# Weight splits one place ahead in the first values and in every FFN step, residual turns behind the router logits, and other moves of order in a block with experts

**Profiler page.** One profiled execution on the slowest core, in us unless ns is written; L12 is line 12 of the kernel. 1 busy time (PEld: TensorE's weight loads), 2 busy tenths in 40 slices (PEclk: granted clock), 3 DMA queues, 4 the chain that ended last, 5 costly groups with the idle time before them and its releaser, 6 DMA issues.

```text
span 1129.9 us, 17641 instructions
## 1 busy us (share of the span) xinstructions
PE 1087.6 (96%) x6992; PEld 792.8 (70%) x6992; DVE 648.0 (57%) x1312; ACT 395.9 (35%) x662; POOL 6.0 (1%) x21
## 2 busy tenths in 40 slices
PE   9989999999999899998999989999999999999995
PEld 5978778987899899998799984444444444444442
DVE  4999996756468999988899752222222222222213
ACT  5512326446364565555675321111111111111112
POOL 2000000000000000000000000000000000000000
PEclk9999999999999999999999989999999999999998
DMA  7544323544245667774533598999999999999994
GB/s 293 170 149 137 106 91 111 172 168 131 75 150 183 210 225 240 247 262 166 181 130 125 203 387 344 421 420 421 419 420 420 421 421 421 421 420 421 420 421 170
DMA packets 56835, 302.61 MB, mean 268 GB/s; under 512 B 6576, under 2 KB 7472, under 8 KB 32176
## 3 DMA queue, kind: packets, MB, share of 16 engines
q1 hardware_dynamic: 53568, 287.60, 66.1%
q10 hardware_dynamic: 3184, 13.87, 3.4%
HBM read 300.39 MB, written 1.05 MB: 267 GB/s over the span
## 4 chain that ended last, share of the span: by engine, by line
PE 76%; DVE 11%; DMA 8%; ACT 2%; issue 2%; ACTq 0%; SPq 0%; DVEq 0%
PE psum L1961 75%; DVE arena L1114 3%; DVE w_low L1114 3%; DMA arena<-in_experts 2%; DMA spare<-in_experts 2%; DMA sq<-in_experts 2%; DVE arena L1117 2%; ACT w_high L634 1%; DVE rt L1117 0%; PE psum L2630 0%; DVE h_low L1114 0%; DMA arena<-in_memT 0%; ACT arena L873 0%; DVE sq L1114 0%; DVE h L1117 0%
## 5 line engine op out<-in xcount | busy, mean ns | idle before, releaser
L1961 PE MATMUL psum<-arena 128*64 128x512 f32 (+5 forms) x1448 | 259.3, 451 | 8.2 <-DMA arena<-in_experts 2.5
L1961 PEld LDWEIGHTS psum<-arena 128*64 128x64 f32 (+2 forms) x1448 | 135.5, 162 | 133.0 <-issue 118.3
L1114 DVE TENSOR_TENSOR w_low<-ring,w_high 128x1024 fp32r<-128x1024 f32 x146 | 176.9, 1220 | 21.5 <-ACT w_high L634 21.0
L634 ACT CAST w_high<-ring 128x1024 fp32r<-128x1024 f32 x146 | 151.1, 1044 | 30.9 <-DMA ring<-in_stream 21.3
L1961 PE MATMUL psum<-h_high,w_high 128*128 128x256 f32 x528 | 151.2, 286 | 4.0 <-DVE w_low L1114 2.5
L1961 PE MATMUL psum<-h_low,w_high 128*128 128x256 f32 x528 | 148.2, 281 | 0.0
L1961 PE MATMUL psum<-h_high,w_low 128*128 128x256 f32 x528 | 148.1, 281 | 0.0
L1961 PE MATMUL psum<-y_high,w_high 128*128 128x256 f32 x480 | 135.8, 283 | 4.1 <-DVE w_low L1114 3.1
L1117 DVE SCALAR_TENSOR_TENSOR arena<-arena,psum 128x512 f32<-128x512 f32 x40 | 27.5, 687 | 192.1 <-ACT arena L1049 185.8
L1961 PE MATMUL psum<-y_low,w_high 128*128 128x256 f32 x480 | 134.4, 280 | 0.0
L1961 PE MATMUL psum<-y_high,w_low 128*128 128x256 f32 x480 | 134.4, 280 | 0.0
(11 more groups left out here) (260 smaller groups left out, 1441.1 us busy)
## 6 DMA issues: line engine op xcount, KB each, us to landing
ring<-in_stream SPq DMA_DIRECT2D x180, 512.0 KB, 3.5
arena<-in_experts SPq DMA_DIRECT2D x85, 1024.0 KB, 26.2
parts<-in_experts SPq DMA_DIRECT2D x27, 1024.0 KB, 26.4
ring<-in_experts SPq DMA_DIRECT2D x27, 1024.0 KB, 26.1
spare<-in_experts SPq DMA_DIRECT2D x16, 1024.0 KB, 26.8
x<-in_experts SPq DMA_DIRECT2D x9, 1024.0 KB, 25.7
arena<-in_experts ACTq DMA_DIRECT2D x8, 1024.0 KB, 7.0
sq<-in_experts SPq DMA_DIRECT2D x8, 1024.0 KB, 26.5
```

The lines of the kernel that those rows point to most:

```text
L634: act.copy(wh[:, high_slot(m)], ring[:, n_ % RING]).then_inc(hi_ready, 1)
L1114: return dve.tensor_tensor(o, a, b, op)
L1961: return pe.matmul(o, a, b, start=start, stop=stop, skip_group_check=True)
```

**Timings so far.**

| | before |
|---|---|
| median of 3 runs | 1130.48 us (1128.76 to 1131.59) |
| profiled execution | 1131.74 us, span 1129.9 us, granted TensorE clock 0.994 |
| TensorE busy | 1087.6 us, 96% of the span |
| VectorE busy | 648.0 us, 57% |
| ScalarE busy | 395.9 us, 35% |
| DMA | 302.61 MB, mean 268 GB/s |
| chain that ended last, by engine | TensorE 76%, VectorE 11%, DMA 8%, ScalarE 2%, issue 2% |

**Reference program.**

```python
# 256 tokens, width 1024, float32. First block:
x = x + rms_norm(merged_attention_and_ssm(rms_norm(x)) @ w_out)
x = x + rms_norm(memory_cross_attention(rms_norm(x), rms_norm(mem)))
h = rms_norm(x)
up = causal_depthwise_conv(h @ w_up, conv_w, 3) + conv_b     # 2 * 2816 wide
gate, val = split(up)
x = x + rms_norm((gelu(gate) * val) @ w_down)
# Second block:
qk, v, o, i_f, u, vg = split(rms_norm(x) @ w_in_2)
y_m = head_rms(sigmoid(o) * mlstm_chunkwise(silu(conv(qk)), v, i_f)) * g
y_g = head_rms(gelu(u) * spatial_mix(rms_norm(gelu(vg)))) * g
x = x + concat(y_m, y_g) @ w_out_2
xn = rms_norm(x)
# router: 4 groups of 8 experts, one group and 2 experts per token
out = rms_norm(x + sum_of_chosen(w_e * ((silu(xn @ w_gate[e]) * (xn @ w_up[e])) @ w_down[e]))) * final_g
```

**Change tried.** Six moves. (1) In the loop that fills the rotation table, the low parts of the k and v units are made one place sooner. (2) In the FFN, tables say at which of three places of a step a low part is made; they are written anew, so that from step 2 on each is made one place or more sooner, and ScalarE makes the high part of the first of a step at the step's start. At the end of the FFN ScalarE makes the second block's first high parts before it waits for the last hidden values. (3) In the second block, `decay_in(1)` and the low parts of some units move in VectorE's list. (4) TensorE makes the turns of x for k 0 to 3 behind all the logits instead of between them, and does 7 and 6 filler matmuls where there were 5 and 4; ScalarE copies the last two residual banks behind the router's first exponentials. (5) TensorE takes the output tiles in another order. (6) At the end ScalarE squares all four banks without waiting for VectorE's reads of them, VectorE takes three products, and the fourth is made together with its scale; the store order follows.

```diff
-LOWS = {0: (("fv", 2), ("fg", 3), ("dn", 0)), 1: (("fv", 3), ("dn", 1), ("fg", 4)), 2: (None, None, None)}
-for j in range(3, FT):
-    LOWS[j] = (("fv", j + 1) if j + 1 < FT else ("dn", FT - 3), ("dn", j - 1) if j < FT - 3 else None,
-               ("fg", j + 2) if j + 2 < FT else None)
-LOWS[FT - 2] = (("fv", FT - 1), ("dn", FT - 4), None)
-LOWS[FT - 1] = (("dn", FT - 3), ("dn", FT - 2), None)
+LOWS = {0: (("fv", 2), ("fg", 3), ("dn", 0)), 1: (("fv", 3), ("dn", 1), None),
+        2: (("fv", 4), None, ("dn", 2)), 3: (("fg", 5), None, ("fv", 5))}
+for j in range(4, FT - 3):
+    LOWS[j] = (("dn", j - 1), ("fg", j + 2), ("fv", j + 2))
+LOWS[FT - 3] = (("fg", FT - 1), ("fv", FT - 1), ("dn", FT - 4))
+LOWS[FT - 2] = (("dn", FT - 3), None, ("dn", FT - 2))
+LOWS[FT - 1] = (("dn", FT - 1), None, None)
+for j in range(2, FT):
+    HIGHS[j] = (max(UNIT_AT[unit] + 1 for unit in LOWS[j] if unit is not None), 0)
+FIRST_HIGH = {j: UNIT_AT[LOWS[j][0]] + 1 for j in range(2, FT)}
...
             for j in range(FT):
                 b = j % 3
+                if j in FIRST_HIGH:
+                    weights_high(FIRST_HIGH[j])
...
+            weights_high(UNIT_AT["v2", 2] + 1)
+            square_banks(6, "dn", lambda i: ("dn", FT - 1))
             act.wait_ge(hid_ready, FT)
             act.dma_start(mixw, dram["mixw"]).then_inc(s_par2, 16)
-            weights_high(UNIT_AT["v2", 2] + 1)
-            square_banks(6, "dn", lambda i: ("dn", FT - 1))
...
-            for i in range(3):
+            for i in range(4):
                 row_squares(i)
             residual_rows(0)
             residual_rows(1)
-            row_squares(3)
-            residual_rows(2)
-            residual_rows(3)
             act.wait_ge(rt_max, 1)
             for tt in range(TT):
                 act.activation(rsm[:, tt, 8:12], lg[:, tt, 0:NG], ACT.Exp, bias=rsm[:, tt, 0:1],
                                accum_out=rsm[:, tt, 1:2]).then_inc(rt_exp, 1)
+            residual_rows(2)
+            residual_rows(3)
...
             for i in range(4):
-                if i % 2:
-                    act.wait_ge(y_gained, i)
-                else:
-                    act.wait_ge(y_rows, n_rounds * 4 + (i + 1))
+                act.wait_ge(y_rows, n_rounds * 4 + (i + 1))
                 act.activation(scrap[:, i], ybank[i % 2][i // 2][:], ACT.Square, accum_out=tsum[:, i // 2, i % 2:i % 2 + 1]
                                ).then_inc(tok_sums, 1)
...
-                if k == 5:
-                    weights_low("v", 0)
-                if k == 6:
-                    weights_low("v", 3)
+                for key, i in {4: (("k", 3),), 5: (("v", 1),), 6: (("v", 3),)}.get(k, ()):
+                    weights_low(key, i)
...
-                for key, i in {0: (("q", 3),), 1: (("k", 0),), 2: (("k", 1),), 3: (("k", 2),), 4: (("k", 3),),
-                               5: (("v", 1),)}.get(k, ()):
+                for key, i in {0: (("q", 3),), 1: (("k", 0),), 2: (("k", 1),), 3: (("k", 2),), 4: (("v", 0),),
+                               5: (("v", 2),)}.get(k, ()):
                     weights_low(key, i)
...
             dve.wait_ge(*xb.read(("gT", 0)))
             decay_in(0)
+            decay_in(1)
             dve.wait_ge(*pb.read(("ug", 1)))
             gelu_inner(two(ug, 1), two(ugs, 1))
-            decay_in(1)
+            weights_low("qk2", 4)
...
-            for i in (1, 0, 3, 2):
-                if i % 2:
-                    dve.wait_ge(y_rows, n_rounds * 4 + (i + 1))
-                else:
-                    dve.wait_ge(tok_sums, 4 + i + 1)
+            for i in range(3):
+                dve.wait_ge(tok_sums, 4 + i + 1)
                 some = slice((i // 2) * 512, (i // 2) * 512 + 512)
                 tt_(result[:, i % 2, some], ybank[i % 2][i // 2][:], final_row[:, some], ALU.mult).then_inc(y_gained, 1)
             token_scale(4).then_inc(scales, 1)
             dve.wait_ge(scales, 9)
-            dve.wait_ge(y_gained, 4)
-            for c in range(2):
-                some = slice(c * 512, c * 512 + 512)
-                ts(result[:, 0, some], result[:, 0, some], rstd[:, 0:1], ALU.mult).then_inc(res_ready[0], 1)
+            dve.wait_ge(y_gained, 1)
+            ts(result[:, 0, 0:512], result[:, 0, 0:512], rstd[:, 0:1], ALU.mult).then_inc(res_vector, 1)
+            stt(result[:, 1, 512:D], ybank[1][1][:], rstd[:, 1:2], final_row[:, 512:D], ALU.mult, ALU.mult
+                ).then_inc(res_vector, 1)
...
-            for n_ in range(4, 6):
-                out_tiles(n_, range(0, 2))
-            for n_ in range(6):
+            out_tiles(4, range(0, 2))
+            for n_ in range(2):
+                out_tiles(n_, range(2, 4)).then_inc(used, 1)
+            out_tiles(5, range(0, 2))
+            for n_ in range(2, 6):
                 out_tiles(n_, range(2, 4)).then_inc(used, 1)
...
             for k in range(4):
                 token_logits(k)
-            for k in range(4):
-                turn(k, k == 0)
...
             ins.then_inc(lg_done, 1)
-            for k in range(4, 8):
-                turn(k, k == 4)
-            for _ in range(5):
+            for k in range(8):
+                turn(k, k % 4 == 0)
+            for _ in range(7):
                 mm(dbank[1][:, 0:P], ident[:], ones[:], True, True)
```

More of the change, by code:

```diff
@@ L398, in program @@
         silu_done = sem("silu_done")
-        y_rows, res_ready = sem("y_rows"), (sem("result_lower_ready"), sem("result_upper_ready"))
+        y_rows, res_vector, res_scalar = sem("y_rows"), sem("result_vector_ready"), sem("result_scalar_ready")
         eplan = [(("xv", i), "mem") for i in range(2)]
@@ L519, in _ @@
                         sp.dma_start(held[n % HELD], experts[n]).then_inc(expert_in[n % HELD], 16)
-            for c in range(2):
+            for tt, c in ((0, 0), (1, 0), (1, 1), (0, 1)):
                 some = slice(c * 512, c * 512 + 512)
-                for tt in range(TT):
-                    sp.wait_ge(res_ready[tt], c + 1)
-                    sp.dma_start(out[:, tt, some], result[:, tt, some]).then_inc(s_out, 16)
+                sp.wait_ge(res_scalar if tt != c else res_vector, c + 1)
+                sp.dma_start(out[:, tt, some], result[:, tt, some]).then_inc(s_out, 16)
             sp.wait_ge(s_out, 64)
@@ L1088, in _ @@
             act.wait_ge(scales, 9)
[L1089 to L1092, removed]
+            for tt, c in ((1, 0), (0, 1)):
+                some = slice(c * 512, c * 512 + 512)
+                act.wait_ge(y_gained, 2 * c + tt + 1)
+                act.mul(result[:, tt, some], result[:, tt, some], rstd[:, tt:tt + 1]).then_inc(res_scalar, 1)
         @block.vector
@@ L1573, in _ @@
             add_gained(6, "dn", "norm1", yh, yl, 16)
+            weights_low("v2", 3)
             squares_added(7)
@@ L1624, in _ @@
             gelu_twice(FT + 3, two(ug, 0), two(ugs, 0))
-            weights_low("qk2", 4)
             def decay_in(i):
@@ L1727, in _ @@
             convolved(1)
+            gated_qk(1)
             weights_low("qk2", 7)
-            gated_qk(1)
             weights_low("o2", 2)
@@ L2576, in _ @@
             mm(o[:, 2 * NE:3 * NE], ones[:], selm[:, 1], False, True).then_inc(rank_done, 1)
-            for _ in range(4):
+            for _ in range(6):
                 mm(dbank[1][:, 0:P], ident[:], ones[:], True, True)
```

**After the run.** The kernel needs nearly the same time, 0.39% less.

The changed kernel takes 1126.92 us (median; 1131.29 us before on the same chips), a ratio of 0.9961 with a 95% interval of 0.9948 to 0.9973. That is 4.4 us faster by the medians, 3.1 to 5.9 us by the interval. The forecast was 1123.5 us, 7 us faster, with a range of 1117.5 to 1128.5 us. One of the 15 runs of the changed kernel, at 1227.92 us with a granted clock of 0.847, was in a slower state and is left out of the ratio. The spans of the two profiled executions, 1129.9 and 1125.9 us, are 4.0 us apart.

A forecast was written before the change was run, and what follows sets the result against it. TensorE was taken to set the pace, with short waits for VectorE. Terms 1.5 + 2.5 + 1.5 + 1.5 + 1 = 8 us, taken as 7 as VectorE may hand some back, gave 1123.5 us, range 1117.5 to 1128.5 us.

The forecast's parts named there:

- The second block, counted as nothing: Second block: the moves in VectorE's list there were credited with nothing in the sum.
- First values, foretold as 1.5 us: First values stage: TensorE waits 3.7 us for low parts; VectorE's arithmetic stays the same in sum, so 1.5 us credited.
- 2.5 us for the early wait: Early FFN: a 2.6 us TensorE wait ends with a low part now made a step sooner, giving 2.5 us.
- 1.5 us for the end: FFN's end: low parts stand on VectorE's chain; moving them and the high parts gives about 1.5 us.
- the 127 us of unbroken TensorE work: FFN, behind the early wait: the following 127 us of TensorE work carry the 2.5 us gain on.
- the way to a slower kernel: Turns and fillers outlast the router's choice, low clock lasts longer, early high parts delay ScalarE's convolution: 1133 us; slower, chance 0.05.
- Router, foretold as 1.5 us: Before the logits: eight turns, 1.8 us, leave the stretch and fill TensorE's later 2.9 us wait; 1.5 us credited.
- a clock that stays up: Router, before the experts: less idling may keep full clock, worth up to 3 us; under an even chance, nothing credited.
- The end, foretold as 1 us: Kernel's end: four squares without waits give about 1 us.

**Why the prediction came out 2.6 us too large.**

Eight kernels have one profile each: the kernel before, the changed one, and six in which a part of the change is put back, is put in alone, or is altered. Four of them have the old FFN order and four the new one.

**Where the 4.4 us came from: the second block, the first values and the end.** With the FFN part and the router part both put back to the old order, the kernel still took 1127.95 us beside 1131.62 us (ratio 0.9958, 0.9935 to 0.9982), as much as the whole change gives (0.9961). By the traces these three are worth 2.2, 0.7 and 1.0 us, 3.9 us in all; no run separates them by its time. The prediction had credited them 0, 1.5 and 1 us.

**The second block, counted as nothing, was the largest steady gain.** Two stretches of it, from the first products to the next sums of squares and from the gate products to the router's first logits, took 12.09 and 89.15 us before and 11.27 and 87.80 us after, and in the other six profiles they were at one of these two pairs within 0.15 us, according to whether the kernel had the new second block. The first is a low part that now stands one place sooner, ahead of the sums of squares (a line of the change that the diff above leaves out):

```diff
             add_gained(6, "dn", "norm1", yh, yl, 16)
+            weights_low("v2", 3)
             squares_added(7)
```

TensorE had waited for it in the kernel before, 537 to 551 us, and no longer did in the changed one:

```profile
PE psum L1961 <- DVE w_low L1114: 0.6, 1, 0.6
```

The second is a low part that stood ahead of arithmetic that TensorE waited for. VectorE's timeline and TensorE's, before:

```profile
584.65 1.23 DVE L1114 TENSOR_TENSOR w_low<-ring,w_high 128x1024 fp32r<-128x1024 f32 x1 [1.94 <-ACT w_high L634]
585.79 0.74 DVE L1111 TENSOR_SCALAR arena<-psum,arena 128x256 f32<-128x256 f32 x2
...
586.58 1.14 PE L1961 MATMUL psum<-arena 128*64 128x128 f32 x16 [1.08 <-DVE arena L1111]
```

VectorE stood 1.94 us for ScalarE's high part, then made a low part that nothing waited for yet (unit 4 of `qk2`), and TensorE waited 1.08 us for what came after. In the changed kernel the low part stands behind that arithmetic, and TensorE went on without a wait:

```profile
584.47 1.10 PE L1958 MATMUL psum<-arena,head_sel 4*128 4x256 f32 x4
585.50 2.02 PE L1958 MATMUL psum<-arena 128*64 128x128 f32 x32
```

**First values, foretold as 1.5 us: the mechanism was right, and half of it was given back.** From the first product to the end of the loop the changed kernel gained 1.6 us, but VectorE's total had not changed, and at 114.65 us TensorE met a wait that had not been there (its waits, 50 to 120 us):

```profile
PE psum L1958 <- DVE w_low L1115: 2.2, 2, 1.7
PE psum L1958 <- DVE parts L1115: 0.8, 1, 0.8
```

Over the whole stage 173.73 us became 172.99 us, 0.7 us less. Four of the five kernels with the new order showed this within 0.06 us. In the fifth, the one with the parameter loads issued later, the stage took 173.71 us; there the clock was granted at 0.66 from 70 to 75 us, behind a wait of 1.8 us, where it was 1.00 in the changed kernel.

**FFN, foretold as 2.5 us for the early wait and 1.5 us for the end: the step that failed.** The FFN part put into the kernel before alone gave a ratio of 1.0005 (0.9988 to 1.0021), and taking it out of the change left the ratio at 0.9954 where it had been 0.9961. By the traces it breaks into three pieces.

First, the early steps became 1.9 us shorter (50.1 us with the old FFN, 48.3 us with the new one, means of four and of three profiles). The wait for the value unit was gone, but TensorE then waited 2.3 us at the next down product, because the hidden values and with them the low parts came late: ScalarE's six small parameter loads, 3.4 us of the chain, stood ahead of a tanh, as they had in the kernel before. With them issued in step 15 instead of step 3 the wait fell to 0.2 us and the stretch to 45.5 us, though the time of 1126.47 us can't be told from the 1126.92 us with them in step 3. The prediction took the low part that ended the wait for its cause and did not follow the chain one step back to the engine that held it.

Second, the end of the FFN became longer, not shorter: the last four down units took 14.4 us with the old FFN in all four profiles, whatever the distance between matmuls, and 15.0, 15.4, 17.1 and 17.4 us with the new one. By the traces, making each part one place sooner outran the weights' arrival: from 390 to 520 us ScalarE waited for the stream of weights 0.7 us in 2 waits before and 12.2 us in 13 waits in the changed kernel, and 12.4 us in 13 with the FFN part alone. No kernel was run with this end alone put back. The timelines of VectorE and ScalarE in step 19 of the changed kernel:

```profile
505.86 1.05 ACT L637 CAST w_high<-ring 128x1024 fp32r<-128x1024 f32 x1 [1.79 <-DMA ring<-in_stream]
506.94 1.23 DVE L1115 TENSOR_TENSOR w_low<-ring,w_high 128x1024 fp32r<-128x1024 f32 x1 [0.96 <-ACT w_high L637]
507.87 1.05 ACT L637 CAST w_high<-ring 128x1024 fp32r<-128x1024 f32 x1 [0.97 <-DMA ring<-in_stream]
509.35 0.42 DVE L1118 SCALAR_TENSOR_TENSOR arena<-arena 128x256 f32<-128x256 f32 x1 [1.19 <-ACT arena L890]
...
519.85 0.68 DVE L1115 TENSOR_TENSOR arena<-psum,rb 128x512 f32<-128x512 f32 x1
```

ScalarE waited 1.79 and 0.97 us for units on their way from HBM, VectorE waited 0.96 and 1.19 us for ScalarE behind them, and in an order that is fixed the step's own arithmetic waited with them. The prediction had named high parts at the step's start that delay ScalarE only as the way to a slower kernel. The last step began at 519.85 us; before, it had begun here:

```profile
517.32 0.68 DVE L1114 TENSOR_TENSOR arena<-psum,rb 128x512 f32<-128x512 f32 x1
```

TensorE then waited 2.37 us in one piece for the last hidden values, where it had waited 0.82 and 0.54 us. In the three executions in which that stretch was longest (15.4, 17.1 and 17.4 us) the clock was also granted at 0.81, 0.66 and 0.81 from 525 to 530 us, in or behind that wait, so part of their time is the low level of 1.2 GHz instead of 2.4 GHz.

Third, the prediction took the 127 us of unbroken TensorE work in the middle as fixed. It is not. The same matmuls stood 117.3, 118.7 or 120.0 ns apart, at a full granted clock and with TensorE always busy. From the fourth down product to the last four units it was 132.46 us before against 135.77 us in the changed kernel, 3.3 us, more than the early steps had won. The distance makes 3.0 us of that (1128 matmuls at 2.7 ns).

With two filler matmuls put in at three places the distance changed at each of them and at no other place, so in that execution it was set where TensorE resumed after a break, and then held. It does not follow from the FFN's order alone: four kernels with the old FFN showed 117.3 ns twice and 118.7 ns twice. With the new FFN it was 120.0 ns twice, 118.7 ns once, and 117.3 and 118.7 ns by turns once. Nor does it take an edit: the kernel before and the one with the router part alone have the same instructions up to the FFN's end, and stood at 117.3 and 118.7 ns in the FFN and at 117.3 and 120.0 ns from 315 to 324 us. So the 3.0 us can't be put down to the new tables. Whether the new order draws the slower distances more often is open; eight profiles don't decide it.

In two of the four executions with the new FFN a low clock came on top: behind early waits of 2.5 and 2.4 us it was granted at 0.66 from 380 to 385 us, and the next down product began 10.15 and 10.09 us after the fourth, against 9.05 us in the changed kernel.

The Trainium skill (TensorE: Matmul & The Clock Gate, "Wait — 56ns, not 53.3ns?") gives the start-to-start time of back-to-back matmuls at the full clock as the columns over 2.4 GHz and about 2.5 ns, which would be an estimate of 109 ns for 256 columns. The FFNs here, where each matmul has a weight load of its own, did not reach it: none of their distances was below 117 ns. The Trainium skill's advice not to judge by matmul busy time (Trainium Kernel Development and Optimization, "Performance Expectations") is borne out: 120.00 and 119.91 us busy out of 120 stood for 1023 and 1000 matmuls. The busy time of the weight loads, 120.00 and 119.73 us, did not tell them apart either.

**Router, foretold as 1.5 us: seen in the traces, not in the times.** From the first logits to the end of the first gather the old order took 45.26, 45.28 and 43.85 us and the new one 42.65, 43.04, 41.94, 44.27 and 41.90 us, 2.0 us less by the means. The clock makes part of the spread. With the new order it was granted at 0.82 twice and at 0.69 once during the turns and fillers; they then outlasted the router's choice, and the ranks began 9.5 and once 11.2 us after the sums of squares began, against 8.7 us at full clock. The prediction had named this too as a part of the way to a slower kernel. The router part put into the kernel before alone measured 0.9999 (0.9988 to 1.0011), and with and without it on top of the first values, the second block and the end the ratios were 0.9954 and 0.9958. So at most 1.4 us of it reaches the time by the run of that part alone; where the rest goes is not settled. The prediction gave a clock that stays up less than an even chance; it stayed up in two of five profiles with the new order.

**The end, foretold as 1 us, was 1.0 us.** From the start of the last scatter matmul to the first scaling the kernel took 6.13 us before (1118.38 to 1124.51 us) and 5.09 us after (1115.46 to 1120.55 us). That time saved ahead of the experts reaches the end also held: from the end of the first gather to the last pair of scatters but one 409.7 us before and 409.6 us after.

So the direction was right, and so were the mechanisms of the first values, the router's turns and the end, as the traces show them. Two terms failed: the FFN, 4 us foretold and 0 measured, where the early wait hung on ScalarE's loads and the sooner parts waited for their weights, and the second block, counted as nothing without a reason and worth 2.2 us in the traces. That the time came out inside the range owes something to luck: the two errors go against each other, and without the second block's 2.2 us the kernel would have taken some 1129.1 us (an estimate, 1126.92 and 2.2), outside the range.

**What to carry to other kernels.**

Moving work one place earlier in a fixed order pays only where its inputs are there; else the engine waits on the load and takes the step's own arithmetic with it, so look at what the mover waits for in the profile (here 1.79 and 0.97 us for loads, ahead of a wait of 2.37 us on TensorE). When a wait ends with one instruction, follow the chain one engine further back before pricing its removal: here small DMA issues ahead of a tanh held it. And when a long busy stretch changes length, count the matmuls in it before blaming or crediting the edit, because a difference of 2% can arise at the point where TensorE resumes, and did so here between two executions of the same instructions. Price the small moves as well: two of them in the second block, credited with nothing, gave the largest steady gain.

**What the runs showed of the hardware.**

A long run of 128x256 matmuls that each follow a weight load kept one of three distances from start to start, 117.3, 118.7 or 120.0 ns, at a full granted clock. Over the 1128 matmuls in the middle of this FFN that is up to 3.0 us, two thirds of what the whole change brought. Two small matmuls of another kind in between were enough to change it, in either direction (117.3 to 118.7 to 117.3 to 118.7 ns), and the same instructions showed different distances in two executions (117.3 and 118.7 ns).
